# Output-projection chunks moved between transposition and attend, and the order of VectorE's work at a feed-forward's head

## The chip, the core and the metric

The kernel is one program on one NeuronCore of a Trainium2 chip. Its time is the device time of one execution, in microseconds (us). Engines are named TensorE (PE in the rows), VectorE (DVE), ScalarE (ACT), GpSimd (POOL) and SyncE (SP, which here only issues loads).

## What is computed

Two transformer blocks in a row over 256 tokens of width 1024, in float32. The part that matters is the second layer of the second block: a causal windowed attention with 16 heads and a sink, then a feed-forward with a short convolution.

```python
def swa_sink_attention(q, kk, vv, sinks):
...
    s = jnp.einsum('bnqhgd,bnkhd->bnhgqk', qb, kk)
...
    m = jnp.maximum(jnp.max(s, axis=-1, keepdims=True), sink)
    p = jnp.exp(s - m)
    denom = jnp.sum(p, axis=-1) + jnp.exp(sink - m)[..., 0]
    o = jnp.einsum('bnhgqk,bnkhd->bnhgqd', p, vv) / denom[..., None]
...
def second_block(...):
...
            m = swa_sink_attention(q, kk, vv, sinks[j]) @ w_o[j]
        x = x + rms_norm(m, mix_post_g[layer])
        f = conv_glu_ffn(rms_norm(x, ffn_pre_g[layer]), ffn_w_in[layer], ffn_conv_w[layer],
                         ffn_conv_b[layer], ffn_w_out[layer])
        x = x + rms_norm(f, ffn_post_g[layer])
```

## The kernel before

All weights come as a stream of units of 128 x 2048 float32 (1 MB), numbered in the order of use: U_QKV, U_GATE, ..., U_Q (4 units), U_WO (4, the output projection `w_o` of the second attention), U_GLU1 (33, the last feed-forward). SyncE loads unit n into buffer n % 3 as soon as VectorE has finished with unit n-3. ScalarE rounds the unit to a high half (`split`, L624, tile `w_hi`), VectorE subtracts that from the unit and gets the low half (`split`, L1501, tile `w_lo`). `next_split(n)` on either engine splits unit n+3. Activations are kept as a high and a low half too (`x_hi`, `x_lo`), and a product is three matmuls: low by high, high by high, high by low. A unit of an up-projection is 48 matmuls of 256 columns (L974 to L976), a down-projection unit 24 of 512 columns (L980 to L982).

Nothing schedules the work: the order on each engine is the order of the code, and the engines wait for each other by counting semaphores. So an instruction holds up all that stands behind it on its engine.

**The second attention** (TensorE from L1407) goes through eight pairs of heads, p = 0 to 7. For a pair TensorE issues the next pair's scores (`score2`, L1422 and L1425), the transposition of the even head's probabilities (`turn`, three transposes, L1168), that of the odd head's, and the attend (`attend2`, L1180), which multiplies both heads' transposed probabilities by the values. A transposition writes the one bank `down[2]`, from which ScalarE copies to `probs_t` (`probs_out`, L693); the odd head's transposition waits for the even head's copy, the attend for the odd head's. In ScalarE's queue stand, pair after pair: the exponentials of the next pair's even head (`exps2`, L922), the even head's copy, the exponentials of the next odd head, the sinks of the next pair (`sinks2`, L931), the odd head's copy, and a weight split or the attend's result (`attention_out`, L699).

The output projection is threaded between these. `out_chunk(u, c)` (L1435) is the part of output unit u that reads chunk c (the result of pair c): six matmuls of 256 columns (L1446 to L1448), into banks named `up` and `aux` in the rows. The table `out_behind` says by pair which chunks stand ahead of the even head's transposition, and which between the two transpositions. The last chunk (c = 7) of all four units comes behind the last pair.

**The last feed-forward's head.** After the attention comes the post-norm of the attention (`post_sums`), the new activations' halves (`lower`, L1724) and then `glu` on each engine. TensorE multiplies U_GLU1 first (`first_unit`, L1010): all matmuls with the weight's high half, which lies in `mid`, then those with its low half. Then `spread` (L1075) broadcasts the reciprocal root of the variance over a bank, `aux`, and U_GLU1+1, +2 and +3 follow, and with U_GLU1+4 the first down-projection, which waits for the first pair's `mid` (L1925). The root's way is: VectorE's `variance` (L1716), GpSimd's power (L553), TensorE's `spread`, VectorE's copy to `rows` (`rows_out`, L1705). `rows` scales each up-projection's output (L1895), with which the first pair's elementwise chain begins on VectorE, ScalarE and GpSimd (L872, L1909, L863, L590, L883, L1925). On VectorE these lines stand in the way of all:

```python
            for n in (U_WO + 1, U_WO + 2, U_WO + 3):
                next_split(STRAIGHT, n)
            glu(U_GLU1, 1, FFNPRE1)
```

that is, the low halves of U_GLU1, U_GLU1+1 and U_GLU1+2, then `glu`: the variance, the low half of U_GLU1+3, the copy to `rows`.

Of the kernel before, what the change touches and what calls it, by code (L numbers as in the profile page):

```python
# [66 lines left out]
U_WO = U_Q + 4  # L67
# [157 lines left out]
STRAIGHT = Straight()  # L225
# [3 lines left out]
def build(nc, x, w_stream, params, consts, bands, rpb, positions, out):  # L229
    ctx = ExitStack()  # L230
    with ctx:
# [737 lines left out]
        def _(pe):  # L969
# [14 lines left out]
            def tile(at, n, t, fill, chunks_from=None):  # L984

                s = n % RING
                if t == 0:
                    pe.wait_ge(w_lo_ready, at.unit(n + 1))
                    if reads_before(n):

                        pe.wait_ge(up_read, at.up(reads_before(n)))
                for c in range(DC):
                    if chunks_from is not None and t == 0:
                        pe.wait_ge(x_ready, chunks_from + c + 1)
                    ins = product(up[s][:, t * T:(t + 1) * T], c * UC + t * P, s, x_hi[fill % 2][:, c, :],
                                  x_lo[fill % 2][:, c, :], c == 0, c == DC - 1)
                if t == 1:
                    ins.then_inc(unit_done, 1)
# [163 lines left out]
            def turn(h, plan):  # L1162

                pe.wait_ge(pn_ready, h + 1)
                if h >= 1:
                    pe.wait_ge(pt_ready, h)
                for src, dst in plan:
                    ins = nc.tensor.transpose(down[2][:, dst:dst + P], probs[h % 3][:, src:src + P], ident[:, :])  # L1168
                ins.then_inc(pt_done, 1)

            def attend_pair(h, chunk, fill, v, plan):

                pe.wait_ge(pt_ready, h + 2)
                banks = (down[3],) if fill == X_O2 else (down[3], aux)
                if chunk >= len(banks):
                    pe.wait_ge(x_ready, DC * fill + chunk - len(banks) + 1)
                bank = banks[chunk % len(banks)]
                for k, (kc, src, width, q0) in enumerate(plan):
                    for half in range(2):
                        ins = m(bank[half * HD:(half + 1) * HD, q0:q0 + width], v(half, kc),  # L1180
                                probs_t[half][:, src:src + width], start=(k == 0), stop=(k == len(plan) - 1),
                                skip_group_check=True)
                        if k == len(plan) - 1:
                            ins.then_inc(o_done, 1)
# [79 lines left out]
            n = U_WOUT  # L1264
# [64 lines left out]
            n = U_POOL  # L1329
# [51 lines left out]
            def partners(n, first_tile):  # L1381

                pe.wait_ge(up_read, UP_INDEX[n] + 1)
                for t in range(2):
                    ins = m(up[n % RING][:, t * T:(t + 1) * T], ccol("perm2", 0, P), proj[:, first_tile + t, :],
                            start=(t == 0), stop=True, skip_group_check=True)
                ins.then_inc(rot_done, 1)
# [23 lines left out]
            def score2(h):  # L1411
                if h % 4 == 0:
                    pe.wait_ge(rot_ready, 3 + 2 + h // 4)
                if h == 0:
                    pe.wait_ge(x_new, 4 * POST.index(FFNPOST0) + 4)
                    pe.wait_ge(mask_ready, 1)
                else:
                    pe.wait_ge(p_ready, 16 + h)
                for k, (col, t, keys) in enumerate(causal):
                    for half in range(2):  # L1420
                        rows_ = slice(half * HD, (half + 1) * HD)
                        m(down[half][:, col:col + keys], proj[rows_, 4 + h // 2, t * P:(t + 1) * P],  # L1422
                          proj[rows_, h // 8, 0:keys], start=(k == 0), stop=False, skip_group_check=True)
                for half in range(2):
                    m(down[half][:, 0:P + T], ident_bf[:, :], mask2_bf[:, :], start=False, stop=True,  # L1425
                      skip_group_check=True).then_inc(s_done, 1)

            def attend2(h):

                def v(half, kc):  # L1430
                    kv = 2 * (h // 8) + half
                    return v_tok2[:, kc, kv * HD:(kv + 1) * HD]
                attend_pair(16 + h, h // 2, X_O2, v, causal_attend)

            def out_chunk(u, c, tiles=(0, 1)):  # L1435
# [13 lines left out]
                if c == DC - 1:  # L1449
                    if tiles == (1,):  # L1450
                        ins.then_inc(unit_done, 1)
                    elif u % 2:
                        ins.then_inc(wo_done, 1)

            out_behind = {1: ((), ((0, 0),)), 2: (((1, 0), (0, 1)), ((1, 1),)), 3: (((2, 0), (2, 1)), ((0, 2), (1, 2))),
# [3 lines left out]
            score2(0)  # L1459
            tile(STRAIGHT, U_Q + 2, 0, X_Q)  # L1460
            partners(U_Q + 1, 6)
            for p in range(8):
                if p + 1 < 8:
                    score2(2 * p + 2)
                if p == 0:
                    tile(STRAIGHT, U_Q + 2, 1, X_Q)
                    pe.wait_ge(v_ready, 5)
                if p == 1:
                    partners(U_Q + 2, 8)
                    tile(STRAIGHT, U_Q + 3, 1, X_Q)  # L1470
                if p == 2:
                    partners(U_Q + 3, 10)
                for u, c in out_behind.get(p, ((), ()))[0]:
                    out_chunk(u, c)
                turn(16 + 2 * p, causal_turn)
                if p == 0:
                    pe.wait_ge(rot_read, 5)
                    tile(STRAIGHT, U_Q + 3, 0, X_Q)
                for u, c in out_behind.get(p, ((), ()))[1]:
                    out_chunk(u, c)  # L1480
                turn(16 + 2 * p + 1, causal_turn)
                attend2(2 * p)
            for t in range(TT):
                for u in range(4):
# [6 lines left out]
        def _(dve):  # L1491
# [3 lines left out]
            def split(at, n):  # L1495

                s = n % RING
                if n in far_hi and n not in far_lo:
                    dve.wait_ge(unit_done, n - RING + 1)
                dve.wait_ge(w_hi_ready, at.unit(n + 1))  # L1500
                v.tensor_tensor(lo_of(n), w32[s][:, :], hi_of(n).bitcast(F32), ALU.subtract).then_inc(w_lo_ready, 1)  # L1501

            def next_split(at, n):
                if n + RING < N_UNITS:
                    split(at, n + RING)
# [196 lines left out]
            def rows_out(k):  # L1702

                dve.wait_ge(rows_done, PRE.index(k) + 1)
                v.tensor_copy(rows[k % 2][:, 0:T], aux[:, 0:T]).then_inc(rows_ready, 1)  # L1705
                dve.wait_ge(rows_ready, PRE.index(k) + 1)

            def variance(k, t, count):

                sums = sums_of(k)  # L1710
                if t == BOTH:
                    out_, a_, b_ = stat[:, k, 0:TT], sums[:, :, 0], sums[:, :, 1]
                else:
                    out_, a_, b_ = stat[:, k, t:t + 1], sums[:, t, 0:1], sums[:, t, 1:2]
                dve.wait_ge(*count)
                v.scalar_tensor_tensor(out=out_, in0=a_, scalar=RMS_EPS, in1=b_, op0=ALU.add, op1=ALU.add)\  # L1716
                    .then_inc(var_ready, 1)
# [212 lines left out]

            def glu(base, layer, k_pre):
                variance(k_pre, BOTH, (pre_squared, 4 * PRE.index(k_pre) + 8))
                next_split(STRAIGHT, base)
                rows_out(k_pre)
                for j in range(3):
                    glu_pair(STRAIGHT, base, layer, j, k_pre)
                with dve.Fori(0, GLU_ROUNDS) as i:
                    at = Looped(i, 4, 2)
                    chain.enter(i, 4)
                    glu_pair(at, base, layer, 3, k_pre)  # L1940
                    glu_pair(at, base, layer, 4, k_pre)
                chain.leave(GLU_ROUNDS)
                for j in range(3 + 2 * GLU_ROUNDS, PAIRS2):
                    glu_pair(STRAIGHT, base, layer, j, k_pre)

            glu(U_GLU0, 0, FFNPRE0)
            post_sums(FFNPOST0, down_bank, row_b, 0, (row_b_landed, 32))
            lower([("kv_g", X_KV)])
# [63 lines left out]
            attention_out(X_O2, 7)  # L2012
            post_sums(MIXPOST1, wo_bank, row_b, 1, (row_b_landed, 32))
            lower([("ffn_pre1", X_FFN1)])
            for n in (U_WO + 1, U_WO + 2, U_WO + 3):
                next_split(STRAIGHT, n)
            glu(U_GLU1, 1, FFNPRE1)
            post_sums(FFNPOST1, down_bank, row_a, 0, (row_a_landed, 64))

# [144 lines left out]
```

## Time and profile before

| | |
|---|---|
| Median of 3 runs | 904.81 us (904.54 to 908.03) |
| Profiled execution, its own time | 907.95 us |
| Its span, first to last instruction | 906.1 us |
| Mean granted TensorE clock | 0.985 of full |
| TensorE matmuls | 849.4 us busy, 94% of the span |
| VectorE | 620.1 us, 68% |
| ScalarE | 469.6 us, 52% |
| GpSimd | 134.9 us, 15% |
| DMA | 152.55 MB, 168 GB/s mean |

A matmul's duration in the rows reaches beyond the start of the next, since matmuls are pipelined: the distance from start to start tells what one costs. A start time is counted from the span's beginning. "Idle before" in square brackets is how long the engine had nothing to do ahead of the row, with the instruction that ended the wait.

### The profile page before, as it was taken

To read this page: it belongs to the slowest core of one execution; us is meant where nothing else is said; L and a number is where in the kernel's file an instruction comes from. 1 tells how busy PE (TensorE), PEld (TensorE's weight loads), DVE (VectorE), ACT (ScalarE), POOL (GpSimd) and SP (SyncE) were. 2 spreads that over 40 slices of the span, in tenths; PEclk is the share of its full clock that TensorE was granted. 3 is DMA by queue.
4 is the path that set the end of the run, shared out by engine and by line. 5 is a ranking of instruction groups with operands and counts; after the bars stand their busy time and mean duration, and the time that the engine had idled before them with its cause. 6 is when DMAs were issued, how large, how long until landed. Compare 5 with 4: busy or idle time off the path is not lost.

```text
span 906.1 us, 15493 instructions
## 1 busy us (share of the span) xinstructions
PE 849.4 (94%) x6073; PEld 788.2 (87%) x6073; DVE 620.1 (68%) x815; ACT 469.6 (52%) x680; POOL 134.9 (15%) x131
## 2 busy tenths in 40 slices
PE   4997998998999999978999999999988799999997
PEld 4997887998899999968999999979776699999996
DVE  6876565669755555696776776877763767767776
ACT  5544667235444444455654554674664465545553
POOL 2261111005100000010112112000221011121110
PEclk9999999999999999999999999999999899999999
DMA  7962233462665555544355455435320444554541
GB/s 287 307 229 94 94 118 115 170 250 93 232 257 185 185 185 186 186 146 157 140 186 203 169 186 205 166 140 187 130 103 1 169 141 167 183 216 158 185 175 47
DMA packets 23064, 152.55 MB, mean 168 GB/s; under 512 B 2443, under 2 KB 3683, under 8 KB 5475
## 3 DMA queue, kind: packets, MB, share of 16 engines
q1 hardware_dynamic: 21648, 145.44, 45.1%
q10 hardware_dynamic: 1363, 6.37, 1.9%
q8 instruction: 37, 0.61, 0.3%
q14 instruction: 16, 0.13, 0.0%
HBM read 150.71 MB, written 1.09 MB: 168 GB/s over the span
## 4 chain that ended last, share of the span: by engine, by line
PE 67%; DVE 6%; ACT 2%; issue 1%; POOL 0%; DVEq 0%; POOLq 0%; ACTq 0%
PE up L974 13%; PE up L976 13%; PE up L975 13%; PE down L980 7%; PE down L981 6%; PE down L982 6%; DVE w_lo L1501 2%; PE up L1010 1%; PE down L1043 1%; PE down L1045 1%; PE down L1180 1%; PE down L1422 1%; PE down L1049 1%; PE up L1446 1%; DVE mid L1767 1%
## 5 line engine op out<-in xcount | busy, mean ns | idle before, releaser
L1501 DVE TENSOR_TENSOR w_lo<-w,w_hi 128x2048 fp32r<-128x2048 f32 x132 | 306.5, 2327 | 77.8 <-ACT w_hi L624 77.6
L974 PE MATMUL up<-x_lo,w_hi 128*128 128x256 f32 x1248 | 357.0, 286 | 1.3 <-DVE w_lo L1501 1.3
L975 PE MATMUL up<-x_hi,w_hi 128*128 128x256 f32 x1248 | 354.1, 284 | 0.0
L976 PE MATMUL up<-x_hi,w_lo 128*128 128x256 f32 x1248 | 354.1, 284 | 0.0
L624 ACT ACTIVATE w_hi<-w 128x2048 fp32r<-128x2048 f32 x132 | 251.6, 1908 | 71.1 <-PE down L982 27.5
L974 PEld LDWEIGHTS up<-x_lo,w_hi 128*128 128x128 f32 x1248 | 240.5, 193 | 3.7 <-DVE w_lo L1501 2.1
L975 PEld LDWEIGHTS up<-x_hi,w_hi 128*128 128x128 f32 x1248 | 240.6, 193 | 1.2
L976 PEld LDWEIGHTS up<-x_hi,w_lo 128*128 128x128 f32 x1248 | 240.4, 193 | 0.0
L980 PE MATMUL down<-w_hi,mid 128*128 128x512 f32 x256 | 100.1, 391 | 0.7 <-DVE w_lo L1501 0.7
L981 PE MATMUL down<-w_hi,mid 128*128 128x512 f32 x256 | 100.0, 391 | 0.0
L982 PE MATMUL down<-w_lo,mid 128*128 128x512 f32 x256 | 99.6, 389 | 0.0
L872 ACT ACTIVATE region<-region,par 128x256 f32<-128x256 f32 x88 | 48.2, 595 | 90.3 <-DVE region L1895 90.3
L590 POOL TENSOR_TENSOR region<-region 128x512 f32<-128x512 f32 x18 | 52.7, 2929 | 239.1 <-DVE region L1909 214.6
L1909 DVE SCALAR_TENSOR_TENSOR region<-region,par 128x256 f32<-128x256 f32 x176 | 77.3, 480 | 11.2 <-ACT region L872 7.0
L553 POOL TENSOR_TENSOR stat<-stat,neg_half 128x1 f32<-128x1 f32 (+1 forms) x17 | 10.6, 626 | 349.2 <-DVE stat L1737 214.8
L1895 DVE TENSOR_TENSOR region<-up,rows 128x512 f32<-128x512 f32 x44 | 30.3, 690 | 43.1 <-PE up L976 43.1
L982 PEld LDWEIGHTS down<-w_lo,mid 128*128 128x128 f32 x256 | 48.1, 188 | 10.3
L980 PEld LDWEIGHTS down<-w_hi,mid 128*128 128x128 f32 x256 | 48.2, 188 | 10.0 <-issue 0.9
L981 PEld LDWEIGHTS down<-w_hi,mid 128*128 128x128 f32 x256 | 48.2, 188 | 8.8
L883 ACT ACTIVATE mid<-region 128x512 fp32r<-128x512 f32 x22 | 13.9, 632 | 67.1 <-POOL region L590 61.0
L561 POOL TENSOR_SCALAR probs<-probs,small 128x256 f32<-128x256 f32 (+1 forms) x64 | 28.0, 454 | 132.7 <-DVE small L1641 132.7
L754 ACT ACTIVATE region<-up,par 128x256 f32<-128x256 f32 x32 | 13.4, 471 | 59.6 <-PE up L976 57.4
(243 smaller groups left out, 1049.8 us busy)
## 6 DMA issues: line engine op xcount, KB each, us to landing
w<-w_stream SPq DMA_DIRECT2D x134, 1024.0 KB, 4.8
gates<-vec_store ACTq DMA_DIRECT2D x5, 1024.0 KB, 6.3
region<-rpb SPq DMA_DIRECT2D x2, 768.0 KB, 12.2
gates<-x_in SPq DMA_DIRECT2D x2, 512.0 KB, 4.1
result<-res SPq DMA_DIRECT2D x4, 256.0 KB, 2.0
con<-consts SPq DMA_DIRECT2D x1, 801.0 KB, 6.3
proj<-bands ACTq DMA_DIRECT2D x1, 544.0 KB, 5.2
gates<-vec_store ACTq DMA_DIRECT2D x1, 512.0 KB, 3.8
```

The costliest lines, as they stand in the source:

```text
L590: g.tensor_tensor(glu_m, glu_g, glu_c[1], ALU.mult).then_inc(mid_f32, 1)
L624: a.activation(hi_of(n), w32[s][:, :], ACT.Copy).then_inc(w_hi_ready, 1)
L872: ins = a.activation(glu_c[kind][:, t, :], glu_u[kind][:, t, 2:T + 2], ACT.Identity, bias=pdyn(f"conv{layer}", col + 3), scale=pdyn(f"conv ...
L974: m(out_ap, w_hi[slot][:, w_cols:w_cols + P], xl, start=first, stop=False, skip_group_check=True)
L975: m(out_ap, w_hi[slot][:, w_cols:w_cols + P], xh, start=False, stop=False, skip_group_check=True)
L976: return m(out_ap, w_lo[slot][:, w_cols:w_cols + P], xh, start=False, stop=last, skip_group_check=True)
L980: m(out_ap, xl, w_hi[slot][:, w], start=first, stop=False, skip_group_check=True)
L981: m(out_ap, xh, w_hi[slot][:, w], start=False, stop=False, skip_group_check=True)
L982: return m(out_ap, xh, w_lo[slot][:, w], start=False, stop=last, skip_group_check=True)
L1501: v.tensor_tensor(lo_of(n), w32[s][:, :], hi_of(n).bitcast(F32), ALU.subtract).then_inc(w_lo_ready, 1)
L1895: v.tensor_tensor(glu_u[kind][:, :, 2:T + 2], pair_view(up[n % RING][:, :]), twice(rows[k_pre % 2][:, 0:T]), ALU.mult).then_inc(up_read, 1)
L1909: ins = v.scalar_tensor_tensor(out=glu_c[kind][:, t, :], in0=glu_u[kind][:, t, tap:T + tap], scalar=pdyn(f"conv{layer}", col + tap), in1=g ...
```

## The change

In the attention, `out_behind` gets a third list per pair: chunks that stand behind the odd head's transposition and ahead of the attend. In pairs 3 to 6 one chunk of the second list goes there, in pair 7 two. At the head of the second layer's feed-forward VectorE does the variance directly after U_GLU1's low half, then U_GLU1+1's, then the copy to `rows`, then U_GLU1+2's and U_GLU1+3's. The first layer's feed-forward is unchanged.

```diff
-            out_behind = {1: ((), ((0, 0),)), 2: (((1, 0), (0, 1)), ((1, 1),)), 3: (((2, 0), (2, 1)), ((0, 2), (1, 2))),
-                          4: (((3, 0), (3, 1), (2, 2)), ((0, 3), (1, 3))), 5: (((3, 2), (2, 3)), ((3, 3), (0, 4), (1, 4))),
-                          6: (((2, 4), (3, 4)), ((0, 5), (1, 5))),
-                          7: (((2, 5), (3, 5)), ((0, 6), (1, 6), (2, 6), (3, 6)))}
+            out_behind = {1: ((), ((0, 0),), ()), 2: (((1, 0), (0, 1)), ((1, 1),), ()),
+                          3: (((2, 0), (2, 1)), ((0, 2),), ((1, 2),)), 4: (((3, 0), (3, 1), (2, 2)), ((0, 3),), ((1, 3),)),
+                          5: (((3, 2), (2, 3)), ((3, 3), (0, 4)), ((1, 4),)), 6: (((2, 4), (3, 4)), ((0, 5),), ((1, 5),)),
+                          7: (((2, 5), (3, 5)), ((0, 6), (1, 6)), ((2, 6), (3, 6)))}
...
                 turn(16 + 2 * p + 1, causal_turn)
+                for u, c in out_behind.get(p, ((), (), ()))[2]:
+                    out_chunk(u, c)
                 attend2(2 * p)
...
             def glu(base, layer, k_pre):
                 variance(k_pre, BOTH, (pre_squared, 4 * PRE.index(k_pre) + 8))
-                next_split(STRAIGHT, base)
-                rows_out(k_pre)
+                if layer:
+                    next_split(STRAIGHT, base - 2)
+                    rows_out(k_pre)
+                    next_split(STRAIGHT, base - 1)
+                    next_split(STRAIGHT, base)
+                else:
+                    next_split(STRAIGHT, base)
+                    rows_out(k_pre)
...
-            for n in (U_WO + 1, U_WO + 2, U_WO + 3):
-                next_split(STRAIGHT, n)
+            next_split(STRAIGHT, U_WO + 1)
             glu(U_GLU1, 1, FFNPRE1)
```

TensorE, pair 4, from the last matmuls of chunk (0, 3) to the attend, before (`probs1` is the odd head's tile, `w_hi2` and `w_lo2` are U_WO+1's halves):

```order
L1448 MATMUL aux<-w_lo1,x_hi0 128x256
L1446 MATMUL up1<-w_hi2,x_lo0 128x256
L1447 MATMUL up1<-w_hi2,x_hi0 128x256
L1448 MATMUL up1<-w_lo2,x_hi0 128x256
L1446 MATMUL aux<-w_hi2,x_lo0 128x256
L1447 MATMUL aux<-w_hi2,x_hi0 128x256
L1448 MATMUL aux<-w_lo2,x_hi0 128x256
L1168 MATMUL down2<-ident,probs1 128x128 x3
L1180 MATMUL down3<-probs_t0,v_tok 64x256
```

and of the change:

```order
L1448 MATMUL aux<-w_lo1,x_hi0 128x256
L1168 MATMUL down2<-ident,probs1 128x128 x3
L1446 MATMUL up1<-w_hi2,x_lo0 128x256
L1447 MATMUL up1<-w_hi2,x_hi0 128x256
L1448 MATMUL up1<-w_lo2,x_hi0 128x256
L1446 MATMUL aux<-w_hi2,x_lo0 128x256
L1447 MATMUL aux<-w_hi2,x_hi0 128x256
L1448 MATMUL aux<-w_lo2,x_hi0 128x256
L1180 MATMUL down3<-probs_t0,v_tok 64x256
```

The three transposes of the odd head have moved ahead of chunk (1, 3); pairs 3, 5 and 6 read alike, and in pair 7 two chunks stand behind them.

VectorE at the last feed-forward's head, before (`mid` holds U_GLU1's high half, `w_lo0` is U_GLU1+1's low half, `w_lo1` U_GLU1+2's, the last `w_lo2` U_GLU1+3's):

```order
L1501 TENSOR_TENSOR w_lo2<-w32_2,mid 128x2048
L1501 TENSOR_TENSOR w_lo0<-w32_0,w_hi0 128x2048
L1501 TENSOR_TENSOR w_lo1<-w32_1,w_hi1 128x2048
L1716 SCALAR_TENSOR_TENSOR stat<-square_sums 128x2
L1501 TENSOR_TENSOR w_lo2<-w32_2,w_hi2 128x2048
L1705 COPY rows0<-aux 128x256
L1895 TENSOR_TENSOR region<-up2,rows0 128x2x256
```

and of the change (its line numbers are higher by 2):

```order
L1503 TENSOR_TENSOR w_lo2<-w32_2,mid 128x2048
L1718 SCALAR_TENSOR_TENSOR stat<-square_sums 128x2
L1503 TENSOR_TENSOR w_lo0<-w32_0,w_hi0 128x2048
L1707 COPY rows0<-aux 128x256
L1503 TENSOR_TENSOR w_lo1<-w32_1,w_hi1 128x2048
L1503 TENSOR_TENSOR w_lo2<-w32_2,w_hi2 128x2048
L1897 TENSOR_TENSOR region<-up2,rows0 128x2x256
```

The variance has moved ahead of two low halves, and the copy to `rows` ahead of two; the first scaling still stands behind all four. The other engines' order is the same.

## Rows read from the trace of the kernel before

**Rows 1.** The page: granted TensorE clock in 40 slices, and the last chain's shares.

```profile
PEclk9999999999999999999999999999999899999999
...
PE 67%; DVE 6%; ACT 2%; issue 1%; POOL 0%; DVEq 0%; POOLq 0%; ACTq 0%
```

**Rows 2.** Waits of TensorE, whole span: us in total, times, longest us.

```profile
PE down L1180 <- ACT probs_t L693: 6.5, 10, 1.2
```

**Rows 3.** Timeline of TensorE, pair 5: start us, us, instruction, idle before.

```profile
678.27 0.49 PE L1168 MATMUL down<-ident,probs 128*128 128x128 f32 x3
678.52 0.36 PE L1446 MATMUL up<-x_hi,x_lo 128*128 128x256 f32 x1
...
680.76 0.49 PE L1168 MATMUL down<-ident,probs 128*128 128x128 f32 x3
681.83 0.87 PE L1180 MATMUL down<-probs_t,v_tok 128*64 128x256 f32 x8 [0.58 <-ACT probs_t L693]
```

**Rows 4.** Timeline of TensorE (pair 4) and of ScalarE (pairs 4 and 5).

```profile
673.77 0.49 PE L1168 MATMUL down<-ident,probs 128*128 128x128 f32 x3
674.84 0.87 PE L1180 MATMUL down<-probs_t,v_tok 128*64 128x256 f32 x8 [0.58 <-ACT probs_t L693]
...
672.53 0.49 ACT L693 ACTIVATE probs_t<-down 128x384 f32<-128x384 f32 x1 [0.81 <-PE down L1168]
...
673.72 0.21 ACT L931 ACTIVATE small<-small 128x4 f32<-128x4 f32 x1
674.30 0.49 ACT L693 ACTIVATE probs_t<-down 128x384 f32<-128x384 f32 x1 [0.38 <-PE down L1168]
...
679.98 0.21 ACT L931 ACTIVATE small<-small 128x4 f32<-128x4 f32 x1
```

**Rows 5.** Timeline of VectorE, head of the last feed-forward.

```profile
709.75 2.28 DVE L1501 TENSOR_TENSOR w_lo<-w,mid 128x2048 fp32r<-128x2048 f32 x1
711.95 4.48 DVE L1501 TENSOR_TENSOR w_lo<-w,w_hi 128x2048 fp32r<-128x2048 f32 x2
716.35 0.15 DVE L1716 SCALAR_TENSOR_TENSOR stat<-square_sums 128x2 f32<-128x2 f32 x1
719.16 2.29 DVE L1501 TENSOR_TENSOR w_lo<-w,w_hi 128x2048 fp32r<-128x2048 f32 x1 [2.66 <-ACT w_hi L624]
721.37 0.42 DVE L1705 COPY rows<-aux 128x256 f32<-128x256 f32 x1
721.83 0.69 DVE L1895 TENSOR_TENSOR region<-up,rows 128x512 f32<-128x512 f32 x1
...
733.20 0.69 DVE L1925 TENSOR_TENSOR mid<-region,mid 128x512 fp32r<-128x512 f32 x1
...
737.97 2.28 DVE L1501 TENSOR_TENSOR w_lo<-w,w_hi 128x2048 fp32r<-128x2048 f32 x1
```

**Rows 6.** Timeline of TensorE and GpSimd, the same head.

```profile
712.08 2.17 PE L1010 MATMUL up<-x_hi,w_lo 128*128 128x256 f32 x16 [0.78 <-DVE w_lo L1501]
...
716.58 0.70 POOL L553 TENSOR_TENSOR stat<-stat,neg_half 128x2 f32<-128x2 f32 x1 [13.27 <-DVE stat L1716]
...
717.34 0.71 PE L1075 MATMUL aux<-ident,stat 128*128 128x128 f32 x4 [3.08 <-POOL stat L553]
717.80 0.36 PE L974 MATMUL up<-x_lo,w_hi 128*128 128x256 f32 x1
...
736.64 0.40 PE L980 MATMUL down<-w_hi,mid 128*128 128x512 f32 x1
```

**Rows 7.** Window: length, busy us of PE, PEld, DVE, ACT, POOL, PEclk, DMA share, GB/s.

```profile
718.60:722.00 3.40, 3.40 (x19) 3.40 (x18) 2.80 (x3) 0.53 (x1) 0.00 (x0) 0.50 0.99 376
```

**Rows 8.** Timeline of TensorE, head of the first feed-forward: U_GLU0+1's start, first down-projection.

```profile
420.14 0.36 PE L974 MATMUL up<-x_lo,w_hi 128*128 128x256 f32 x1
...
437.49 0.40 PE L980 MATMUL down<-w_hi,mid 128*128 128x512 f32 x1
```

**Rows 9.** GpSimd's product L590: ns min/median/max, first and last start.

```profile
L590 POOL TENSOR_TENSOR region<-region x18: 1296/3132/3136, 432.0 to 860.6; 128x512 f32<-128x512 f32 x18
```

More of the change, by code:

```diff
@@ L1472, in _ @@
                     partners(U_Q + 3, 10)
-                for u, c in out_behind.get(p, ((), ()))[0]:
+                for u, c in out_behind.get(p, ((), (), ()))[0]:
                     out_chunk(u, c)
@@ L1478, in _ @@
                     tile(STRAIGHT, U_Q + 3, 0, X_Q)
-                for u, c in out_behind.get(p, ((), ()))[1]:
+                for u, c in out_behind.get(p, ((), (), ()))[1]:
                     out_chunk(u, c)
                 turn(16 + 2 * p + 1, causal_turn)
+                for u, c in out_behind.get(p, ((), (), ()))[2]:
+                    out_chunk(u, c)
                 attend2(2 * p)
```

## The prediction

> **What bounds the kernel.** I read the chain of waits first: TensorE holds 67% of the path that ended last [rows 1], so time is won only where TensorE stands still, or where something else lets it run at its full clock. Then TensorE's waits. One kind is a transposed probability tile on its way through ScalarE, 6.5 us in ten places, none over 1.2 us [rows 2]. Another is a single wait of 3.1 us for GpSimd's root, read further down. The change touches both.
>
> The first kind, in TensorE's timeline. In head pair 5 the even head's transposition starts at 678.27, 18 matmuls of three output-projection chunks follow, the odd head's transposition starts at 680.76 and the attend at 681.83, after 0.58 us of idleness [rows 3]. From odd transposition to attend is 1.07 us, of which the transposition itself fills about 0.25 (678.52 - 678.27). The 18 matmuls take 680.76 - 678.52 = 2.24 us: 0.20 for the first and 0.12 for each of the others. Pairs 3, 4, 6 and 7 show the same 1.07 us (pair 4: 673.77 to 674.84 [rows 4]).
>
> The second kind. VectorE makes three low halves in a row, 709.75 to 716.43, and only then the 0.15 us variance at 716.35 [rows 5]. GpSimd's root takes 0.70 from 716.58; TensorE, done with U_GLU1's low pass at 712.08 + 2.17 = 714.25, spreads the root at 717.34 and starts U_GLU1+1 at 717.80 [rows 6]. Soon after this idleness its granted clock is 0.50 (1.2 GHz) from 718.60 to 722.00 [rows 7]. The first feed-forward's same three units took 437.49 - 420.14 = 17.35 us [rows 8]; here they take 736.64 - 717.80 = 18.84 [rows 6]. The half clock cost 1.49 us.
>
> **Part 1: a chunk between transposition and attend, pairs 3 to 7.** Nothing is added; six matmuls pass behind three transpositions in pairs 3 to 6, twelve in pair 7. Ahead of the odd transposition they leave 6 x 0.12 = 0.72 us. Behind it they need 0.25 + 0.20 + 5 x 0.12 = 1.05 us from the transposition's start, and the copy through ScalarE needs 1.07: the cover is just long enough, so the whole 0.72 is won, if ScalarE can take the odd head as early. Queued there ahead of that copy are the next odd head's exponentials and the sinks. In pair 5 the sinks end at 679.98 + 0.21 = 680.19 [rows 4], the odd transposition would end at 680.76 - 0.72 + 0.49 = 680.53: free in time. In pair 4 they do not: the sinks end at 673.93 [rows 4], while the transposition, itself held by the even head's copy (672.53 + 0.49, so about 673.17 instead of 673.77), ends at 673.66. The copy starts at 673.93 instead of 674.30: won 0.37. Pairs 3 and 6 are as pair 5 (the sinks end 0.2 us ahead of the transposition's new end). Pair 7 has no exponentials, and moves two chunks: its 1.51 us of matmuls fills the copy's cover and 0.7 beyond, which is work that was ahead before; won 0.71. Sum 0.72 x 3 + 0.37 + 0.71 = **3.2 us**. All that follows in a pair (attend, scores, maxima, exponentials) is counted from the attend and moves with it. The moved chunks wait for no data that the chunk ahead of them hasn't waited for. Bounds: 1.8 (every pair like pair 4) and 4.0 (0.80 each, a whole chunk with its first matmul).
>
> **Part 2: the head of the last feed-forward.** VectorE's new order: U_GLU1's low half to 712.03, variance, U_GLU1+1's low half to 714.3, row copy, then U_GLU1+2 and U_GLU1+3. Step by step:
> - The root can be asked for at 712.2 instead of 716.58. By its own 0.70 us it is there at 712.9; if GpSimd can't read while VectorE subtracts, at 714.3 + 0.7 = 715.0. GpSimd's product of two tiles takes 1296 ns at least and 3132 in the median [rows 9], so I take the later.
> - TensorE spreads at about 715.05 and starts U_GLU1+1 at 715.5, not 717.80: 2.3 earlier. The idleness shrinks from 3.1 to 0.8, so the stretch at half clock [rows 7] should go too, another 1.49. TensorE would be ready for the first down-projection at 715.5 + 17.35 = 732.85, not 736.64: 3.8 us earlier.
> - But VectorE's own chain hardly moves. U_GLU1+3's low half waited until 719.16 for ScalarE, which waited for a load that starts when U_GLU1's low half is done; both are where they were. The row copy is done by then, U_GLU1+2's half too (716.2 + 2.2 = 718.4). All that is saved there is the copy's 0.46 (721.37 to 721.83, where the first scaling stood). So the first pair's mid low half, 733.20 + 0.69, ends at 733.43, and U_GLU1+5's low half at 737.97 + 2.28 - 0.46 = 739.8 [rows 5].
> - TensorE therefore stands for 0.6 us ahead of the down-projection, starts it at 733.5, ends it 5.47 us later (the unit's length, as 736.64 to 742.11 before), at 739.0, and stands again until 739.8 for U_GLU1+5. Before it began that unit at 742.11. Won **2.3 us**, and from there TensorE is the bound again, as it was.
>
> What is late next is thus VectorE: of 3.8 us, 1.5 are given back. The load of U_GLU1+5 is asked for at 718.4 instead of 716.43. U_GLU1+3's, asked for at 712.03, was in VectorE's hands 7.1 us later, at 719.16, ScalarE's part included; U_GLU1+5's has until 737.5, so some 12 us of cover hide the delay, and it costs the 2.0 us only if they are gone. Bounds: below, if the typical execution has no half clock there, the before side begins U_GLU1+5 at 740.62 and 0.8 is won; above, if VectorE's chain doesn't bind, 3.1 + 1.49 = 4.6.
>
> **A rule against it.** The clock's fall after 717.34 is in the one profiled execution. The Trainium skill (TensorE: Matmul & The Clock Gate, Part 1: The HAM clock gate) says that the monitor runs freely, unrelated to the kernel's start, so what an idle gap costs varies from run to run. The three executions shown, 904.54, 904.81 and 908.03, do differ by about two such stretches, so the 1.49 may be missing in the median. By that rule the sum is 3.2 + 0.8 = 4.0, by the row of the granted clock [rows 7] it is 5.5. The new gaps of 0.8, 0.6 and 0.8 us are each no longer than idleness that left the clock at full in the attention stage (up to 1.2 [rows 2], the clock row at 9 throughout [rows 1]). That GpSimd's median product is 2.4 times its shortest is what the Trainium skill (SBUF — State Buffer, SBUF: two separate sides) says of a port pair that VectorE and GpSimd lock in turn; by it the first gap stays 0.8 us instead of closing, with the sum unchanged.
>
> **The sum.** 3.2 + 2.3 = 5.5 us. The profiled execution took 907.95 (span 906.1), 3.1 above the median of 904.81; I take the difference from the median: **899.3 us**, and a span of 900.6 in a profile with the same clock. A measurement of this kernel can tell 0.5%, 4.5 us, from no change: faster means below 900.3, slower above 909.3.
>
> **The rivals.**
> - The half clock isn't in the typical execution: 904.8 - 4.0 = 900.8. For it the spread of the runs, against it that the idleness (3.08 us, after 0.78 shortly before [rows 6]) is the longest of the stretch. 0.20.
> - ScalarE's queue sets every pair as it sets pair 4 (1.8 us in place of 3.2): 900.7. Against it the 0.2 us of room in pairs 3, 5 and 6; for it, that the room is only that. 0.10.
> - VectorE's chain doesn't bind at the head (4.6 in place of 2.3): 897.0. For it, that in the first feed-forward the down-projection followed its three units without a gap [rows 8]. Against it the mid low half at 733.2 and the load's fixed start. 0.06.
> - The change does not shift what counts: the odd transposition waits for the even copy and the root for something else than the order. The order speaks against it. About 904.5, 0.02.
> - Slower: the clock answers the new small gaps (715, 733, 739, and pairs 3 to 7, where three works now stand close with short waits) with half-clock stretches of its own. Each costs 1.49; up to three leave a gain, from four on it is a loss: 904.8 - 5.5 + 4 x 1.49 = 905.3, and above 909.3 with seven. For it, that the runs differ by such stretches at all; against it, that TensorE's idleness falls in sum. 0.04, of it 0.02 above 909.3.
> - The forecast: 0.58.
>
> **How the numbers follow.** Low end: part 1 at its upper bound of 4.0 and part 2 at 2.9, a quarter of the way from 2.3 to its own: 897.9. High end: part 1 at its lower bound of 1.8 and part 2 at 1.1, near its own of 0.8: 901.9. Outside remain the third rival's best half, the fourth and the slower one, and executions that differ by a stretch. Below 900.3 lie nine tenths of the forecast (0.52), all of the third rival (0.06) and about a third of the first two (0.10): 0.68. Above 909.3: 0.02. Between: 0.30.
>
> **What would show it.** In the profile after: odd transposition to attend still about 1.07 us in pairs 3, 5, 6, without idleness ahead of the attend; ScalarE's copy of pair 4 directly behind the sinks. Last attend about 3.2 us earlier. At the head the variance right behind the first low half, the spread within 1 us of the low pass's end, full clock after it; then new short waits of TensorE for VectorE, about 0.6 us at the first down-projection and 0.8 at U_GLU1+5, 2.3 us gained behind them. It would be wrong if TensorE still waited 0.5 us at the attends, if the half clock stood elsewhere in the head, or if VectorE's first scaling came later than before relative to U_GLU1's low half.

## The result, and the profile after

Ten executions of each kernel, taken in turn, gave 902.53 us for the changed kernel (901.81 to 903.73) and 907.14 us for the one before (904.54 to 909.50). The ratio is 0.9959, 95% interval 0.9944 to 0.9974: 2.4 to 5.1 us less. The forecast was 899.3 with a range of 897.9 to 901.9; the time lies 0.6 us above it. The profiled execution took 902.65 (span 900.9), against 907.95 (906.1) before, and a span of 900.6 had been forecast. So the difference between the two profiled executions, 5.3 us, is close to the 5.5 forecast; the difference of the medians is smaller, 4.6; and the absolute number is off by 3.2.

TensorE's longest waits, as [rows 2] (us in total, times, longest us):

```profile
PE down L1180 <- ACT probs_t L693: 3.6, 5, 1.2
...
PE up L974 <- DVE w_lo L1503: 1.2, 2, 0.6
...
PE down L980 <- DVE mid L1927: 0.4, 1, 0.4
```

The wait at the attends fell from ten places to five. The 3.1 us for GpSimd's root has left the top of the list. In the second of these lines only one wait of 0.61 us is at this head, the other is elsewhere in the kernel. TensorE's timeline of pairs 4, 5 and 7, as [rows 3, 4]. Of pairs 4 and 5 both transpositions (L1168) and the attend (L1180) are shown, of pair 7 the odd transposition and the attend:

```profile
671.57 0.49 PE L1168 MATMUL down<-ident,probs 128*128 128x128 f32 x3
672.73 0.52 PE L1168 MATMUL down<-ident,probs 128*128 128x128 f32 x3
673.92 0.87 PE L1180 MATMUL down<-probs_t,v_tok 128*64 128x256 f32 x8
677.35 0.49 PE L1168 MATMUL down<-ident,probs 128*128 128x128 f32 x3
679.12 0.49 PE L1168 MATMUL down<-ident,probs 128*128 128x128 f32 x3
680.25 0.87 PE L1180 MATMUL down<-probs_t,v_tok 128*64 128x256 f32 x8
...
690.59 0.49 PE L1168 MATMUL down<-ident,probs 128*128 128x128 f32 x3
692.44 0.87 PE L1180 MATMUL down<-probs_t,v_tok 128*64 128x256 f32 x8
```

No idleness stands ahead of these attends any more. ScalarE in pair 4:

```profile
673.28 0.21 ACT L931 ACTIVATE small<-small 128x4 f32<-128x4 f32 x1
673.37 0.49 ACT L693 ACTIVATE probs_t<-down 128x384 f32<-128x384 f32 x1
```

The odd head's copy stands directly behind the sinks, as forecast for this pair alone. VectorE at the last feed-forward's head, as [rows 5]:

```profile
706.87 2.28 DVE L1503 TENSOR_TENSOR w_lo<-w,mid 128x2048 fp32r<-128x2048 f32 x1
709.07 0.15 DVE L1718 SCALAR_TENSOR_TENSOR stat<-square_sums 128x2 f32<-128x2 f32 x1
709.14 2.28 DVE L1503 TENSOR_TENSOR w_lo<-w,w_hi 128x2048 fp32r<-128x2048 f32 x1
712.78 0.42 DVE L1707 COPY rows<-aux 128x256 f32<-128x256 f32 x1 [1.36 <-PE aux L1075]
713.24 2.29 DVE L1503 TENSOR_TENSOR w_lo<-w,w_hi 128x2048 fp32r<-128x2048 f32 x1
716.07 2.29 DVE L1503 TENSOR_TENSOR w_lo<-w,w_hi 128x2048 fp32r<-128x2048 f32 x1 [0.54 <-ACT w_hi L624]
...
729.65 0.69 DVE L1927 TENSOR_TENSOR mid<-region,mid 128x512 fp32r<-128x512 f32 x1
```

and GpSimd and TensorE there, as [rows 6]:

```profile
709.30 2.68 POOL L553 TENSOR_TENSOR stat<-stat,neg_half 128x2 f32<-128x2 f32 x1 [8.88 <-DVE stat L1718]
...
712.03 0.71 PE L1075 MATMUL aux<-ident,stat 128*128 128x128 f32 x4 [0.66 <-POOL stat L553]
712.50 0.36 PE L974 MATMUL up<-x_lo,w_hi 128*128 128x256 f32 x1
...
730.39 0.50 PE L980 MATMUL down<-w_hi,mid 128*128 128x512 f32 x1 [0.39 <-DVE mid L1927]
...
736.75 0.39 PE L974 MATMUL up<-x_lo,w_hi 128*128 128x256 f32 x1 [0.61 <-DVE w_lo L1503]
```

The wait for the root shrank from 3.08 to 0.66 us, and TensorE now waits for VectorE twice, 0.39 us at the first down-projection and 0.61 at U_GLU1+5. The granted clock over U_GLU1+1 to U_GLU1+3 is 1.00 (columns as in [rows 7], which has 0.50 soon after the same start):

```profile
712.50:730.30 17.80, 17.51 (x147) 17.30 (x145) 12.59 (x16) 8.35 (x9) 1.29 (x1) 1.00 0.53 198
```

Where the time went is told best by three stretches of TensorE's timeline, each from the start of one row to the start of another: first attend (L1180) to last attend; last attend to U_GLU1+5; U_GLU1+5 to the last row of the last down-projection (L1049). The column ahead of them is when the first attend starts, all in us; the rows of the experiments are told of below.

| profile | first attend at | to last attend | to U_GLU1+5 | to the end of sums |
|---|---|---|---|---|
| before | 644.94 | 50.39 | 46.78 | 157.78 |
| before, again | 645.99 | 50.40 | 45.30 | 157.79 |
| after | 645.16 | 47.28 | 44.31 | 157.88 |
| after, again | 645.65 | 47.27 | 44.39 | 157.89 |
| attention part alone | 645.19 | 47.28 | 46.79 | 157.78 |
| head part alone | 643.57 | 50.39 | 44.52 | 157.89 |
| first scaling earlier | 642.97 | 47.27 | 42.87 | 157.79 |
| variance first too | 645.50 | 47.28 | 42.77 | 157.89 |
| both chunks behind | 642.12 | 49.23 | 44.27 | 157.89 |
| row copy first | 645.63 | 47.28 | 46.56 | 157.79 |

Against the first profile of before the attention is 3.11 us shorter, and the head 2.47. Behind them the feed-forward takes 157.88 instead of 157.78, so next to nothing is given back. The four engines' program up to the first attend is the same in all ten profiles, and yet they reach it up to 3.9 us apart.

### The profile page after: what moved, and what is told of

Its sections match the earlier page's. It is cut to its first block, busy times and chain, and to the rows that moved or that the text cites. A ratio compares the mean times of both kernels' runs of the same rounds, so it can differ in the third digit from the quotient of the medians.

```text
span 900.9 us, 15493 instructions
## 1 busy us (share of the span) xinstructions
PE 849.5 (94%) x6073; PEld 787.6 (87%) x6073; DVE 618.9 (69%) x815; ACT 469.7 (52%) x680; POOL 137.4 (15%) x131
## 4 chain that ended last, share of the span: by engine, by line
PE 65%; DVE 7%; ACT 3%; issue 1%; DMA 1%; POOL 0%; DVEq 0%; POOLq 0%; ACTq 0%; SPq 0%
PE up L974 12%; PE up L976 12%; PE up L975 12%; PE down L980 6%; PE down L981 6%; PE down L982 6%; DVE w_lo L1503 2%; PE up L1010 1%; ACT w_hi L624 1%; PE down L1043 1%; PE down L1045 1%; PE down L1422 1%; PE down L1180 1%; PE down L1049 1%; PE up L1446 1%
## 5 line engine op out<-in xcount | busy, mean ns | idle before, releaser
L980 PE MATMUL down<-w_hi,mid 128*128 128x512 f32 x256 | 100.2, 391 | 1.1 <-DVE w_lo L1503 0.8
L590 POOL TENSOR_TENSOR region<-region 128x512 f32<-128x512 f32 x18 | 52.7, 2928 | 239.5 <-DVE region L1911 212.9
L553 POOL TENSOR_TENSOR stat<-stat,neg_half 128x1 f32<-128x1 f32 (+1 forms) x17 | 12.7, 744 | 343.5 <-DVE stat L1739 214.8
L980 PEld LDWEIGHTS down<-w_hi,mid 128*128 128x128 f32 x256 | 48.2, 188 | 10.6 <-issue 0.9
```

The source lines that it names most:

```text
L590: g.tensor_tensor(glu_m, glu_g, glu_c[1], ALU.mult).then_inc(mid_f32, 1)
L980: m(out_ap, xl, w_hi[slot][:, w], start=first, stop=False, skip_group_check=True)
```

## The experiments

**The two parts apart.** The attention part alone is the changed kernel with the head's two edits undone:

```diff
-                if layer:
-                    next_split(STRAIGHT, base - 2)
-                    rows_out(k_pre)
-                    next_split(STRAIGHT, base - 1)
-                    next_split(STRAIGHT, base)
-                else:
-                    next_split(STRAIGHT, base)
-                    rows_out(k_pre)
+                next_split(STRAIGHT, base)
+                rows_out(k_pre)
...
-            next_split(STRAIGHT, U_WO + 1)
+            for n in (U_WO + 1, U_WO + 2, U_WO + 3):
+                next_split(STRAIGHT, n)
```

> The attention part of the change alone. Theory A (the gains of the prediction stand, only its base was off: the profiled execution is nearer to the typical one than the median of three was): 3.1 us less than before, 904.0, ratio 0.9966. In the profile the last attend is 3.1 us earlier and the head is as before, with a 3.1 us wait for GpSimd's root. Theory B (part 1 is won in the attention and given back at the head, where VectorE's queue or the clock sets the time): no more than 1.5 us less, ratio above 0.998, although the last attend is 3.1 us earlier.

Measured: 904.63 us against 908.23, ratio 0.9965 (0.9951 to 0.9979). The last attend is 3.11 us earlier counted from the first, the head as before with its wait:

```profile
PE aux L1075 <- POOL stat L553: 3.1, 1, 3.1
```

and with its half clock:

```profile
715.60:719.00 3.40, 3.40 (x20) 3.40 (x19) 2.97 (x3) 0.37 (x1) 0.00 (x0) 0.58 0.79 328
```

So part 1's gain reaches the end whole, and Theory B fell: its 1.5 us at most lie below the interval, 1.9 to 4.4 us.

The head part alone is the kernel before with the head's two edits (the reverse of that diff).

> The head part alone. Theory A: U_GLU1+5 starts about 2.5 us earlier counted from the last attend, where before has the stretch at half clock; the time is 1.0 to 2.5 us less, depending on how often before has that stretch (with it 2.5, without it about 1.0): ratio 0.9973 to 0.9989. Theory B (the head's gain is all in the clock, and the clock's other stretches take it back): ratio 0.9995 to 1.0005.

Measured: 906.13 us against 908.23, ratio 0.9982 (0.9965 to 0.9998). Last attend to U_GLU1+5 is 44.52, 2.26 less than in the first profile of before and 0.78 less than in the second. TensorE's new waits are 0.6 us each:

```profile
PE up L974 <- DVE w_lo L1501: 0.6, 1, 0.6
PE down L980 <- DVE mid L1925: 0.6, 1, 0.6
```

The interval just leaves out no change at all, and it doesn't exclude Theory B's 0.9995. The rows do: 0.78 us are won even against an execution of before without the stretch at half clock, so the gain isn't all in the clock. The two parts measured apart, 3.6 and 2.1 us, add up to 5.7, about 1 us more than the whole change gave, which the intervals allow.

**The kernel before, again.** No edit.

> The kernel before once more, unchanged, for its spread and for another profile. Both theories: ratio 1.000 within 0.002, executions from 904.5 to 909.5. Theory A expects that an execution near 904.7 lacks one or two of the stretches at half clock that the first profile has (eight), and one near 908 has them all, so that the granted clock and the time go together. Rival: the executions differ without the clock, by loads or waits early in the kernel.

Measured: ratio 1.0000 (0.9985 to 1.0015), median 908.24 of 12; the kernel before gave 908.23 of 29 (904.95 to 912.24) beside it. Its profile is of an execution of 907.49. Its head has the same 3.08 us wait as [rows 6], at 718.40, and after it, unlike [rows 7], the full clock:

```profile
718.40:722.00 3.60, 3.60 (x30) 3.60 (x31) 2.13 (x1) 1.44 (x1) 0.00 (x0) 1.00 1.00 405
```

There U_GLU1+1 to the first down-projection takes 736.23 - 718.87 = 17.36 us, against 18.84, and last attend to U_GLU1+5 45.30 instead of 46.78. The 1.48 us between them is the half clock, and it is there in one execution of before and not in the next. But this execution was hardly faster, 907.49 against 907.95: its first attend came 1.05 us later than the other's. The stretch of 81 to 89 us, in the first profile of before and then in this one:

```profile
81.00:89.00 8.00, 5.82 (x37) 5.40 (x38) 5.12 (x12) 4.85 (x17) 3.39 (x8) 0.79 0.36 131
81.00:89.00 8.00, 6.49 (x30) 5.67 (x31) 5.27 (x12) 4.85 (x17) 3.06 (x7) 0.57 0.36 131
```

The expected link of one execution's time with one stretch missing is thus too simple. Nor does an execution's mean granted clock order the times: of the 18 executions of before that stand beside the later experiments, those from 904.18 to 904.56 us have 0.986 to 0.988, and one of 907.05 has 0.990. What counts is where a stretch lies. Of the ten profiles, the three with the earliest first attend (642.12, 642.97 and 643.57) have full clock from 158 to 163 us, where the others have a stretch at half; the earliest of all, of the kernel with both chunks behind, has none at 83 to 89 either:

```profile
83.00:89.00 6.00, 5.20 (x46) 4.96 (x43) 2.98 (x7) 4.68 (x16) 3.60 (x8) 1.00 0.22 91
158.00:163.00 5.00, 5.00 (x43) 4.86 (x41) 2.77 (x3) 0.00 (x0) 0.00 (x0) 1.00 0.90 344
```

That is where the 3.9 us between executions of the same code come from, for the greatest part. From the first L1157 row, near 75 us, to the first attention's first attend is 15.57 us where no such stretch lies in between, 16.22 to 17.08 where there is one, and 17.52 or 17.53 where there are two. From that attend to the first L980 row, near 185 us, is 92.05 to 92.07 us in the three profiles with full clock from 158 to 163, and 93.49 to 93.58 in the other seven. From there to the second attention's first attend is 459.05 to 459.31 in all ten. The start adds up to 0.8 (the first transposition starts between 11.55 and 12.38).

**The changed kernel, again.** No edit.

> The changed kernel once more, unchanged, beside before on the chip of these runs. Theory A (5.6 us are won where before has the stretch at half clock in the head and 4.1 where it has not; the recorded median of before was drawn low): 4.1 to 5.6 us less than before, ratio 0.9938 to 0.9955; in the profile, last attend to U_GLU1+5 is 44.3 us, and input to last attend as in the first profile of it. Rival (part of the gain is given back later, in the feed-forward or its end): ratio 0.996 or more, and more than 157.9 us from U_GLU1+5 to the last down-projection.

Measured: 902.43 us (900.64 to 903.21) against 907.19, ratio 0.9946 (0.9922 to 0.9970). The ratio's interval alone would leave room for the rival's 0.996. The profile doesn't: it repeats the first one's stretches within 0.1 us, and from U_GLU1+5 to the end of sums is 157.89, so nothing is given back later. It also shows a half-clock stretch that costs nothing. While TensorE works on U_GLU1, the first profile has full clock and this one doesn't:

```profile
706.00:710.00 4.00, 3.28 (x27) 3.08 (x27) 4.00 (x6) 1.10 (x4) 0.70 (x1) 1.00 0.02 4
706.00:710.00 4.00, 4.00 (x22) 4.00 (x22) 4.00 (x7) 1.57 (x5) 0.23 (x1) 0.55 0.02 4
```

Yet the spread comes 19.59 us behind the last attend in both (712.03 - 692.44 and 712.51 - 692.92): the lost time falls where TensorE would have waited for the root.

**The first scaling ahead of U_GLU1+3's low half.** The changed kernel with VectorE's chain for the first pair begun one subtraction earlier:

```diff
             def glu_pair(at, base, layer, j, k_pre):
...
+                    if kind == 0 and j == 0 and layer:
+                        next_split(STRAIGHT, base)
                     if kind == 0 and 2 <= j and not ends:
...
                 if layer:
                     next_split(STRAIGHT, base - 2)
                     rows_out(k_pre)
                     next_split(STRAIGHT, base - 1)
-                    next_split(STRAIGHT, base)
```

> The changed kernel, with the first pair's first scaling and its convolution start moved ahead of U_GLU1+3's low half on VectorE (it then stands in VectorE's idle 0.5 us). Theory A (behind the spread VectorE's chain sets the head): the first mid low half is 1.5 to 2 us earlier, the waits of 0.39 and 0.61 us at the first down-projection and at U_GLU1+5 go, U_GLU1+5 starts 1.0 us earlier than in the changed kernel; against before 5.6 us less, ratio 0.9938. Rival (TensorE's pace or the load sets it): U_GLU1+5 starts within 0.2 us of the changed kernel, ratio 0.995.

Measured: 901.41 us against 908.23, ratio 0.9924 (0.9902 to 0.9946). VectorE's first mid low half stands 725.58 - 690.24 = 35.34 us behind the last attend, against 729.65 - 692.44 = 37.21 in the changed kernel: 1.87 earlier.

```profile
713.23 0.68 DVE L1897 TENSOR_TENSOR region<-up,rows 128x512 f32<-128x512 f32 x1
713.86 2.29 DVE L1503 TENSOR_TENSOR w_lo<-w,w_hi 128x2048 fp32r<-128x2048 f32 x1
...
725.58 0.68 DVE L1929 TENSOR_TENSOR mid<-region,mid 128x512 fp32r<-128x512 f32 x1
```

TensorE's two waits are gone:

```profile
733.11 0.28 PE L974 MATMUL up<-x_lo,w_hi 128*128 128x256 f32 x1
```

and U_GLU1+5 starts 1.44 us earlier. This shows that in the changed kernel VectorE's chain sets the head, from the spread to U_GLU1+5, and what it cost. The gain is 1.44 and not 1.0, since the rows put a wait 0.15 to 0.28 us short: from start to start the changed kernel's are 730.39 - (712.50 + 17.35) = 0.54 and 736.75 - (730.39 + 5.47) = 0.89.

**The variance ahead of U_GLU1's low half too.**

```diff
             def glu(base, layer, k_pre):
                 variance(k_pre, BOTH, (pre_squared, 4 * PRE.index(k_pre) + 8))
+                if layer:
+                    next_split(STRAIGHT, base - 3)
...
-            next_split(STRAIGHT, U_WO + 1)
```

> The kernel of e4_scale_first with the variance also ahead of U_GLU1's low half. The root then falls beside U_GLU1's low half instead of U_GLU1+1's, and is locked out there at the most until TensorE's low pass begins. Theory: U_GLU1's low half 0.2 to 0.3 us later, the spread's wait of 0.66 us gone, U_GLU1+5 0.3 to 0.4 us earlier than in e4_scale_first counted from the last attend, its time within 0.1% of that kernel's, ratio to before 0.992 to 0.9935. Rival: the root holds the first low half back in turn (GpSimd gets the port first), and U_GLU1+5 is no earlier.

Measured: 900.94 us against 907.19, ratio 0.9923 (0.9896 to 0.9950). The spread's wait is gone, but U_GLU1+5 came only 0.10 us earlier than in the kernel above, with a wait of its own:

```profile
PE up L974 <- DVE w_lo L1503: 0.3, 1, 0.3
```

In this execution VectorE waited 0.82 us for ScalarE's half of U_GLU1+3 behind the first scaling, which it did not there; most of the step was lost on that. Counted from the last attend, U_GLU1's low half ended 0.36 us later than in the kernel above (17.05 against 16.69), and the load of U_GLU1+3, which waits for it, brought ScalarE's half 0.33 later (22.00 against 21.67). From the low half's end to the start of ScalarE's half is 4.95 us here and 4.98 there, so it is the later low half and not the load's own spread. VectorE's first mid low half stands 0.32 us later (35.66 against 35.34).

**The copy to rows ahead of U_GLU1+1's low half.**

```diff
                 if layer:
-                    next_split(STRAIGHT, base - 2)
                     rows_out(k_pre)
+                    next_split(STRAIGHT, base - 2)
```

> The changed kernel with the copy to rows ahead of U_GLU1+1's low half, so that VectorE is idle while GpSimd takes the root. Theory (VectorE's subtraction locks GpSimd out: 2.68 us for the root in the changed kernel, 0.70 in the kernel before): the root takes 0.70 us, TensorE spreads it without a wait, then waits some 2.5 us for U_GLU1+1's low half; first down-projection 1 to 3 us later than in the changed kernel counted from the last attend. Rival (the root is slow because it stands right behind the variance, or because TensorE's or ScalarE's work is in its way): it takes 2 us or more here too.

Measured, one execution of 905.29 us: with VectorE idle the root takes what it took in before, and TensorE waits for the low half instead:

```profile
709.77 0.70 POOL L553 TENSOR_TENSOR stat<-stat,neg_half 128x2 f32<-128x2 f32 x1 [8.88 <-DVE stat L1718]
...
715.14 0.39 PE L974 MATMUL up<-x_lo,w_hi 128*128 128x256 f32 x1 [2.85 <-DVE w_lo L1503]
```

2.68 us beside a subtraction, 0.70 without: the subtraction holds GpSimd up. In the changed kernel the subtraction starts 0.16 us ahead of the root (709.14 and 709.30), and the root ends 0.56 us behind the subtraction's end (711.98 and 711.42). This is the contention that the Trainium skill (SBUF — State Buffer, SBUF: two separate sides) describes as an exclusive lock, which whichever starts first keeps for its whole instruction, and the trace agrees. The first down-projection stands 734.00 - 692.91 = 41.09 us behind the last attend, against 37.95; a stretch at half clock (0.57 from 716 to 720) followed the 2.85 us wait here too.

**Both chunks behind the odd transposition.** The changed kernel, in pairs 3 to 6:

```diff
-                          3: (((2, 0), (2, 1)), ((0, 2),), ((1, 2),)), 4: (((3, 0), (3, 1), (2, 2)), ((0, 3),), ((1, 3),)),
-                          5: (((3, 2), (2, 3)), ((3, 3), (0, 4)), ((1, 4),)), 6: (((2, 4), (3, 4)), ((0, 5),), ((1, 5),)),
+                          3: (((2, 0), (2, 1)), (), ((0, 2), (1, 2))), 4: (((3, 0), (3, 1), (2, 2)), (), ((0, 3), (1, 3))),
+                          5: (((3, 2), (2, 3)), (), ((3, 3), (0, 4), (1, 4))), 6: (((2, 4), (3, 4)), (), ((0, 5), (1, 5))),
```

> The changed kernel with every chunk of the second list of pairs 3 to 6 behind the odd transposition, none between the two. Theory A (the even head's copy through ScalarE holds the odd transposition 1.16 us after the even one's start whatever stands between; behind it one chunk fits under the odd copy and each further one delays the attend by 0.72): pairs 3 to 6 lose 0.2, 0.65, 0.75 and 0.15 us against the changed kernel, the last attend 1.7 us later, ratio to before about 0.996 to 0.9975. Rival (a chunk costs the same wherever it stands, since TensorE works through): last attend as in the changed kernel within 0.3 us.

Measured: 904.15 us against 907.19, ratio 0.9968 (0.9950 to 0.9986). The last attend is 1.95 us later than in the changed kernel; attend to attend, pairs 3 to 6 lose 0.21, 0.68, 0.84 and 0.21. In pair 5, where all three chunks now stand behind it, the odd transposition starts 1.16 us after the even one, waiting for its copy:

```profile
675.19 0.49 PE L1168 MATMUL down<-ident,probs 128*128 128x128 f32 x3
676.35 0.52 PE L1168 MATMUL down<-ident,probs 128*128 128x128 f32 x3 [0.67 <-ACT probs_t L693]
678.94 0.87 PE L1180 MATMUL down<-probs_t,v_tok 128*64 128x256 f32 x8
```

So there are two copies to cover in a pair, and chunks taken out of the first gap leave the even head's copy bare. Where TensorE waited there anyway in the changed kernel, 0.37 and 0.38 us for `x_lo` in pairs 3 and 6, only 0.21 is lost. The changed kernel's one chunk behind the odd transposition, and the others ahead of it, is what these pairs hold.

## Why the prediction was wrong

**The step that failed is the base.** "The profiled execution took 907.95 ..., 3.1 above the median of 904.81; I take the difference from the median." The median of those three was drawn low. Ten executions of the same kernel, those three among them, have a median of 907.14, and two later sets 908.23 (of 29) and 907.19 (of 18). Of the 18, six lie between 904.18 and 904.56, eight between 906.8 and 908.1, four above 909.1. (Of the 29, four lie below 905.6 and the others from 906.79 on, without such a gap further up.) The three had two of the lowest group, so the profiled execution, taken as the odd one out, was nearer to the typical one. Of the 3.2 us between 899.3 and 902.5, the base makes up 2.3 (907.14 - 904.81). The other 0.9 is the gain, 4.6 where 5.5 was forecast: the 1.49 us for the half clock, a term of part 2, was counted whole, and the traces show it in some executions of before only. From the median of 907.14 the same sum gives 901.6, 0.9 too low. From the profiled execution it gives 907.95 - 5.5 = 902.45, next to the 902.53 measured, but that is partly luck: this execution lies 0.8 above the median, which makes up for the gain's 0.9.

**The mechanisms, point by point.**
- Part 1, 3.2 us forecast: 3.11 in the profiles, and 3.6 in the medians of that part alone (1.9 to 4.4 by the interval of its ratio). Attend to attend the pairs won 0.65, 0.48, 0.66, 0.65 and 0.66, where 0.72, 0.37, 0.72, 0.72 and 0.71 stood. Odd transposition to attend in pair 5 is 680.25 - 679.12 = 1.13 us, and neither the 1.07 of the copy nor the 1.05 counted for the transposition and six matmuls. Pair 7 has the same 0.08 us more than was counted (692.44 - 690.59 = 1.85, against 0.25 + 0.20 + 11 x 0.12 = 1.77), although its copy is done at 691.61, 0.83 us earlier. So it isn't the copy that came too late; the step to the attend had been counted too short. Pair 4 is the one that ScalarE's sinks hold back, by somewhat less than forecast, since the copy starts at 673.37, before the sinks' row ends at 673.49.
- The root is locked out by the subtraction: forecast to be there 2.8 us after it could be asked for, measured 2.68.
- Part 2, 2.3 us forecast where before has the half clock, 0.8 where it hasn't: 2.47 and 0.99. TensorE's new waits, forecast as 0.6 and 0.8, are 0.54 and 0.89 from start to start.
- VectorE is late next: shown by the kernel that moves its first scaling, which won back 1.44.
- Nothing in the remainder of the kernel answers; no stretch at half clock came with the new small waits in any of the four profiles that have both of them.

**The rule against it, and the first rival.** The half clock behind the 3.1 us wait was there in the first profile of before and in that of the attention part alone, and missing in the second of before. It followed the 2.85 us wait of the kernel with the row copy first. None of the six profiles in which TensorE waits 0.66 us or less at the spread has it there. That the shorter wait is what removes it is the likely reading, from few profiles. So the gain of one execution pair is 5.6 or 4.1, and the measured differences, 4.6 (2.4 to 5.1 by the interval) and 4.8, lie between; the first interval leaves out the 5.5 of the forecast and the second, 0.9922 to 0.9970, holds it. That the first rival is true in part of the executions was not provided for: it was given 0.20 as a case of its own, when each median is a mixture. The Trainium skill (TensorE: Matmul & The Clock Gate, Part 1: The HAM clock gate) says that the monitor runs freely and that how many matmuls of one kernel run cold differs from run to run. The traces agree that it differs, 46.78 and 45.30 us for the same code.

**The other rivals.** ScalarE's queue sets pair 4 and no other. VectorE's chain does bind at the head. The clock did not answer new small gaps with stretches of its own: the slower rival fell.

What stays open: how often before has each of its stretches, as only profiled executions show them, and three such heads are too few for a share. Both profiled executions of before, 907.95 and 907.49 us, lie in the middle group; none near 904.5 or above 909 was profiled. That the stretches near 83 and 158 us also set these groups is likely from what they cost, and not shown.

## What to carry to other kernels

Where a copy through another engine stands between two TensorE steps, count the gap from start to start and put as much independent work into it as it holds: here one chunk of six matmuls moved under the odd head's copy won 0.48 to 0.66 us a pair, and moving the remaining ones there too, away from the even head's copy, cost 0.21 to 0.84. Where one engine's queue is reordered to release another, the next work in that queue may be what is late next; here moving the first elementwise step ahead of one more subtraction gave 1.44 us more, and a kernel of 900.9 to 901.4 us. And before a difference is set against a base, ask whether three executions show the base: here their median lay 2.3 us below that of ten.

## What was not expected of the hardware

The same program up to the first attend took from 642.12 to 645.99 us. In unchanged code, one stretch of granted clock 0.50 behind an idle TensorE is present in one execution and absent in the next, worth 1.48 us at the head, and from the first attention's first attend to its output projection 86.9 us with the stretch of 158 to 163 and 85.4 without (L1180 to L1273). A stretch at half clock costs nothing where TensorE would wait next anyway: 19.59 us from the last attend to the spread with it and without. A 0.70 us root of two columns on GpSimd takes 2.68 us when a 2.28 us subtraction of VectorE starts 0.16 us ahead of it, and 2.69 us beside the other subtraction, of U_GLU1.
